# Three operations of a joined attention loop moved within their engines' queues

**Trace summary.** The page is one execution under the profiler, slowest core; times in us unless marked ns, Lnnn a source line. Parts: engine busy times, 40 slices in busy tenths (PEclk is TensorE's granted clock), DMA queues, the critical chain, the costliest instruction groups (busy, mean ns, idle before and its releaser), DMA issues. The chain is left out here.

```text
span 1687.2 us, 37344 instructions
## 1 busy us (share of the span) xinstructions
PE 1524.9 (90%) x13646; PEld 1338.7 (79%) x13646; DVE 945.6 (56%) x1754; ACT 798.3 (47%) x1578; POOL 296.2 (18%) x492
## 2 busy tenths in 40 slices
PE   6999979999989999899999999977776769999896
PEld 6999937777767777599999999955555559999895
DVE  5776154554555455555777635345555547777631
ACT  5775235665555555643444423145445435444431
POOL 1331024333354333200000001041121100000000
PEclk7999979999989999989999999987999969999998
DMA  7445262345543433525555657364344315555640
GB/s 168 145 147 160 94 152 52 78 86 100 99 103 69 81 79 80 131 82 145 149 149 154 174 125 220 125 210 160 102 154 141 112 59 144 144 142 148 158 122 31
DMA packets 285311, 209.84 MB, mean 124 GB/s; under 512 B 29231, under 2 KB 277071, under 8 KB 284768
## 3 DMA queue, kind: packets, MB, share of 16 engines
q1 hardware_dynamic: 275926, 176.32, 40.3%
q0 software_dynamic: 9248, 31.80, 6.6%
q10 hardware_dynamic: 42, 0.44, 0.1%
HBM read 185.67 MB, written 22.85 MB: 124 GB/s over the span
## 5 line engine op out<-in xcount | busy, mean ns | idle before, releaser
L621 PE MATMUL psum<-h_rounded,weights_low 128*128 128x320 f32 x1248 | 391.5, 314 | 1.5 <-DVE weights_low L597 1.5
L623 PE MATMUL psum<-h_rounded,weights_high 128*128 128x320 f32 x1248 | 386.6, 310 | 0.0
L622 PE MATMUL psum<-weighted_x_low,weights_high 128*128 128x320 f32 x864 | 266.5, 308 | 0.0
L621 PEld LDWEIGHTS psum<-h_rounded,weights_low 128*128 128x128 f32 x1248 | 234.9, 188 | 4.8 <-DVE weights_low L597 1.8
L597 DVE TENSOR_TENSOR weights_low<-sbuf_resident,weights_high 128x2048 fp32r<-128x2048 f32 x90 | 205.7, 2287 | 54.1 <-ACT weights_high L582 54.1
L623 PEld LDWEIGHTS psum<-h_rounded,weights_high 128*128 128x128 f32 x1248 | 234.6, 188 | 0.0
L582 ACT CAST weights_high<-sbuf_resident 128x2048 fp32r<-128x2048 f32 x90 | 170.2, 1893 | 95.0 <-PE psum L623 63.7
L1190 ACT COPY sbuf_resident<-psum 64x256 f32<-64x256 f32 x256 | 108.5, 424 | 163.0 <-PE psum L1129 160.7
L622 PEld LDWEIGHTS psum<-weighted_x_low,weights_high 128*128 128x128 f32 x864 | 165.3, 191 | 0.2
L696 DVE SCALAR_TENSOR_TENSOR sbuf_stages<-sbuf_stages,sbuf_resident 128x344 f32<-128x344 f32 (+1 forms) x184 | 105.5, 573 | 56.0 <-ACT sbuf_stages L678 52.1
L678 ACT ACTIVATE sbuf_stages<-sbuf_stages,sbuf_resident 128x336 f32<-128x336 f32 (+1 forms) x76 | 44.2, 581 | 165.0 <-DVE sbuf_stages L1852 164.0
(11 more groups left out here) (442 smaller groups left out, 3113.4 us busy)
## 6 DMA issues: line engine op xcount, KB each, us to landing
sbuf_resident<-in_ffn_w_up_dram SPq DMA_DIRECT2D x88, 512.0 KB, 4.9
sbuf_resident<-in_gdn_w_in_dram SPq DMA_DIRECT2D x48, 512.0 KB, 4.7
sbuf_resident<-in_ffn_w_down_dram SPq DMA_DIRECT2D x32, 704.0 KB, 5.7
sbuf_resident<-in_cache_nsa_kv_dram SPq DMA_DIRECT2D x256, 64.0 KB
sbuf_stages<-in_state_gdn_s_dram POOLq DMA_DIRECT2D x16, 512.0 KB, 9.0
out_gdn_s_sample_dram<-sbuf_stages SPq DMA_DIRECT2D x16, 512.0 KB, 3.8
sbuf_resident<-in_gdn_w_out_dram SPq DMA_DIRECT2D x16, 512.0 KB, 5.5
sbuf_stages<-in_cache_nsa_kv_dram POOLq DMA_DIRECT2D x64, 128.0 KB, 3.5
```

The costliest lines, as they stand in the source:

```text
L621: pe.matmul(out, w_lo, x_hi_tile, start=first, stop=False)
L622: pe.matmul(out, w_hi, x_lo_tile, start=False, stop=False)
L623: return pe.matmul(out, w_hi, x_hi_tile, start=False, stop=last)
```

**Timings so far.**

- median of 3 runs: 1698.88 us (1698.84 to 1702.28)
- the profiled execution: time, span: 1689.01 us, 1687.2 us
- TensorE busy, whole span: 1524.9 us (90%)
- VectorE busy, whole span: 945.6 us (56%)
- ScalarE busy, whole span: 798.3 us (47%)
- pass from 1199.80 to 1230.60 us: TensorE, VectorE, ScalarE busy: 21.79, 17.80, 14.96 us of 30.80
- granted TensorE clock in that pass: 0.94

**Reference program.**

```python
s = einsum('bqgrd,bngd->bgrqn', q_b, cmp_k) * scale - slopes * dist
p_cmp = masked_softmax(s, dist >= 0)            # compressed keys; rows with no valid entry give zeros
o_cmp = einsum('bgrqn,bngd->bqgrd', p_cmp, cmp_v)
imp = einsum('bgrqn,nj->bgqj', p_cmp, overlap)  # importance of each block of 64 positions
_, idx = lax.top_k(imp, top_n)                  # 8 blocks
p_sel = masked_softmax(scores of the selected blocks)
p_win = masked_softmax(scores of the last 512 positions)
o = gate_b[..., 0:1] * o_cmp + gate_b[..., 1:2] * o_sel + gate_b[..., 2:3] * o_win
```

**Change tried.** In ScalarE's queue, the copies of the next sequence's queries and compressed keys and the copy of key group t0 come before the window exponential instead of after it, while the copy of t1 stays after it. Further on, the copy of key group t3 comes after the copy of the second unit's turned weights (`p1`) instead of before it. In VectorE's queue, the validity product `pv` comes before the penalty and the selected maximum instead of after them; the list of steps follows.

```diff
-  dve=steps("mixed_dve", [..., "ssel", "ssn", "spen", "msel", "pv",
+  dve=steps("mixed_dve", [..., "ssel", "ssn", "pv", "spen", "msel",
@@ act_mixed_part
                 done.then_inc(as_.sem, as_.step("ea"))
-                act.wait_ge(ds.sem, ds.count("mwin", i))
-                act.activation(sw, sw, ACT.Exp, bias=mx[:, 2:3], accum_out=sm[:, 2:3]).then_inc(as_.sem, as_.step("ewin"))
                 if not last:
                     act.wait_ge(ps.sem, ps.count("sel", i))
                     act_take_q(act, it)
                     act_turn_keys(act, 0, it)
+                act.wait_ge(ds.sem, ds.count("mwin", i))
+                act.activation(sw, sw, ACT.Exp, bias=mx[:, 2:3], accum_out=sm[:, 2:3]).then_inc(as_.sem, as_.step("ewin"))
+                if not last:
                     act_turn_keys(act, 1, it)
                 act.wait_ge(ps.sem, ps.count("ptw", i))
...
                 done.then_inc(as_.sem, as_.step("eb"))
-                if not last:
-                    act_turn_keys(act, 3, it)
                 act.wait_ge(ps.sem, ps.count("tb", i))
                 act.copy(p1, psum[:, P_BANK[0]:P_BANK[1] + 1, :]).then_inc(as_.sem, as_.step("p1"))
                 if not last:
+                    act_turn_keys(act, 3, it)
                     act_take_pair(act, it).then_inc(as_.sem, as_.step("q"))
@@ dve_mixed_part
                 dve.tensor_tensor(ss[:, PAST:], psum[:, Y_BANK, 64:64 + TS], new, ALU.add).then_inc(ds.sem, ds.step("ssn"))
+                dve.wait_ge(as_.sem, as_.count("ea", i))
+                dve.tensor_tensor(sc_p, sc_p, table("cvalid").unsqueeze(1).to_broadcast([P, 2, 2 * PCMP]), ALU.mult).then_inc(ds.sem, ds.step("pv"))
                 dve.wait_ge(ds.sem, ds.count("ssn", i))
...
                 dve.tensor_reduce(mx[:, 1:2], ss, AX.X, ALU.max, negate=True).then_inc(ds.sem, ds.step("msel"))
-                dve.wait_ge(as_.sem, as_.count("ea", i))
-                dve.tensor_tensor(sc_p, sc_p, table("cvalid").unsqueeze(1).to_broadcast([P, 2, 2 * PCMP]), ALU.mult).then_inc(ds.sem, ds.step("pv"))
                 dve.reciprocal(sm_p[:, :, 0:4], sm_p[:, :, 0:4]).then_inc(ds.sem, ds.step("inva"))
```

More of the change, by code:

```diff
@@ L2228, in nsa_stages @@
                      act=steps("mixed_act", ["ea", "ewin", "ptw", "esel", "p0", "pc", "pts", "eb", "p1", "q"], lag=True),
-                     dve=steps("mixed_dve", ["s00", "s01", "sc0", "sc1", "m0", "mc", "swin", "swn", "mwin", "ssel", "ssn", "spen", "msel", "pv",
+                     dve=steps("mixed_dve", ["s00", "s01", "sc0", "sc1", "m0", "mc", "swin", "swn", "mwin", "ssel", "ssn", "pv", "spen", "msel",
                                              "inva", "ca", "ptn", "mula", "reda", "s10", "s11", "m1", "inv", "c", "invb", "cb", "mul", "red",
```

**Effect.** New time over old: 0.9951, so close to no change.

The kernel after takes 1684.96 us (median of 22 runs, 1679.63 to 1692.63). In the same comparison the kernel before takes 1694.53 us (22 runs). The ratio is 0.9951 with a 95% interval of 0.9933 to 0.9968: 8.3 us less by the ratio (0.0049 x 1694.53; 5.4 to 11.4 us by its interval), 9.6 us by the medians. Two of the 22 executions of the kernel before took 3400.08 and 7973.48 us and are left out of the ratio. The spread from run to run is larger than the gain: the kernel after ranges over 13 us, the other 20 executions of the kernel before over 20 us (1684.37 to 1704.25).

What follows compares the result with a forecast made beforehand. A pass of the attention loop was taken to last as long as its chain of hand-overs between TensorE, ScalarE and VectorE. 7 x (0.76 + 0.92) = 11.8 us off 1698.9 gave 1687.1; with key loss, 1687.5 us was predicted, 1683 to 1694.

Steps and rivals of the forecast that it cites:

- The first term: Second unit's weight copy ahead of the fourth key copy on ScalarE: weights start 0.92 us earlier in each of seven passes.
- the second: First key copy ahead of the window exponential on ScalarE: following key turns move 0.76 us earlier in each of seven passes.
- the loss to the keys: TensorE's wait for the next sequence's keys in a shorter pass: expected to take back 1 or 2 us at most.
- The weight copy's term: Second unit's turned weights on ScalarE, copied before the fourth key group: 0.92 us earlier in each of seven passes.
- The key copy's term: First key copy on ScalarE, with the exponential running under the turn: 0.76 us saved in each of seven passes.
- the slack: Time left for the next keys to land before TensorE needs them: about 2 us in a typical pass.
- The way to slower: Earlier key requests collide with value loads: TensorE waits another 2.9 us in seven passes, 20.3 us, giving 1707 us; slower 0.04.

**Why the prediction was right in size, and partly by luck.**

**The main cause.** The gain comes from the copy of the second unit's turned weights, which was moved ahead of the copy of the fourth key group. Moved alone, it made the kernel 8.4 us faster (1686.6 against 1694.96 us, ratio 0.9935, interval 0.9908 to 0.9963), as much as the whole change (0.9951, 0.9933 to 0.9968). The copy of the first key group, moved alone, gave 5.5 us (0.9969, 0.9943 to 0.9994), which the times don't tell clearly from the whole either; but the loop took 261.7 us with it alone and 258.3 to 264.8 us in three traces of before, against 256.7 us with the weight copy alone. The prediction added up 6.4 us for the weight copy and 5.3 us for the copy of the first key group, 11.8 us in all, expected the next keys to take back 1 or 2 us at most, and gave 1687.5 us. The kernel after measured 1684.96 against 1694.53 us: 9.6 us less by the medians, 8.3 us by the ratio.

**Where luck came in.** The first term held, the second came to nothing, and the loss to the keys was put too low. The total came near all the same, since the weight copy alone measured 8.4 us where 6.4 us were counted, a difference that its interval (6.3 to 15.6 us) doesn't tell from chance. The range of 1683 to 1694 us had also been reckoned from an earlier median of before, 1698.9 us; from 1694.53 us the same sum gives 1682.7 us, just below it.

**The weight copy's term held in size.** It was 0.92 us in each of seven passes, for the time that ScalarE let the turned weights wait. From the end of the weights' turns to the start of the products TensorE took 2.0 or 2.4 us in all 42 passes of the six traces without the move, with nothing in it but the fourth key turn, and 1.1 us in all 35 passes of the five traces with it. A pass lasted 31.8 us on average over those 42 passes, and 30.8 us over the 21 passes that have the move and request the key pages as before.

The clock is part of this, which the sum left out, but not as a plain gain. In the traces without the move the last window key turn of a pass ran at the lower granted clock in 21 of 42 passes (1.11 us or more instead of 0.66 us), in those with it in 0 of 35. Those 21 passes lasted 33.0 us on average (30.4 to 35.9), the other 21 lasted 30.6 us (29.6 to 31.7). So a pass with the move is no shorter than an ordinary pass without it; what is gone is the long passes. For with the move the lower clock comes elsewhere: the weights' turns took 1.4 to 2.0 us instead of 1.09 us in 23 of 35 passes, against 16 of 42 without it, and the first key turn ran at the lower clock in 11 of the 21 passes that request the pages as before, against none of 42. The mean granted clock of the whole loop was 0.83 to 0.87 with the move and 0.81 to 0.87 without. The Trainium skill, "TensorE: Matmul & The Clock Gate", Part 1, says that the default state is throttled and that activity releases the throttle; the traces agree in that the first key turn of one pass of after, which had waited 2.96 us for its pages, took 1.12 us instead of 0.66 us. That the gap ahead of the products tips the clock at the end of the pass is not shown: after the 2.0 us gap 6 passes ended at the lower clock and 21 at the full one, and in all 15 passes with the 2.4 us gap, which ended at the lower clock, the fourth key turn within the gap already ran at it.

**The key copy's term came to nothing, and the loss to the keys was put too low.** Moving the first key copy ahead of the window exponential was counted at 0.76 us a pass, 5.3 us. Alone it gave 5.5 us. Beside the weight copy it gives nothing: the loop took 256.7 us with the weight copy alone, and 257.9 and 253.1 us with all the moves. The prediction had named the cause, a wait for the next sequence's key pages, and called it worth 1 or 2 us, from about 2 us of slack in a pass. TensorE's wait for these pages rose from 7.8 us to 24.8 us, and the transfer came onto the chain that ended last. ScalarE's waits for the first key turn, over seven passes, add up to 0.7 to 1.0 us in three traces of before, 1.8 us with the weight copy alone, and 6.0 and 4.6 us in two traces of after. In one pass of before the first key turn was done at 1204.80, 3.04 us ahead of ScalarE's copy at 1207.84. Against that stand, in a pass of after:

- 0.92 + 0.76 = 1.68 us, by which the two moves themselves ask for the keys sooner;
- 1.37 us, since the pages take longer from the first request to the first turn, 10.66 us (1187.46 to 1198.12) instead of 9.29 us (1194.85 to 1204.14);
- 0.41 us, since the fourth key turn, which frees the pages, ended 0.85 us instead of 0.44 us after the turns ahead of it, at the lower clock;
- 0.46 us, since after a wait of 2.96 us the first key turn itself ran at the lower clock, 1.12 us instead of 0.66 us.

That is 3.92 us against 3.04 us, so ScalarE should wait 0.88 us for the key turn; the trace has 0.83 us. The step that failed is therefore the slack: it was weighed against the transfer as it was before, while the moves use 1.68 us of it and a later, longer transfer and the clock another 2.24 us. And a late key copy now costs more than it did, since the window exponential stands behind it.

The early request shows that the late keys took this term. The first four key pages were requested after the third key turn instead of the fourth, and the first key turn waited for these four alone; then nothing waits for keys any more. The kernel with all moves then took 1681.28 us against 1694.96 us (ratio 0.9912, 0.9889 to 0.9935), close to the 0.9904 that the two moves make if they are multiplied, and its loop 246.3 us. With the key copy put back behind the exponential the loop took 253.0 us, 6.7 us more, and the ratio was 0.9956 (0.9933 to 0.9978). The same early request in the kernel before gave nothing that can be told from noise (0.998, 0.9947 to 1.0012).

**The validity product.** Its move on VectorE was counted as nothing, and alone it measured 0.9994 (0.9971 to 1.0016).

**The way to slower.** The prediction's way to a slower kernel had TensorE waiting another 2.9 us for keys in each pass, which would outweigh the gain. The added wait was (24.8 - 7.8) / 7 = 2.4 us a pass, near that. It did not make the kernel slower, because most of it lies in time in which TensorE would have waited for ScalarE anyway; ScalarE itself waited 0.7 to 0.9 us a pass.

**What stays open.** The loop is 5.7 us shorter (255.5 us, mean of two traces, against 261.2 us, mean of three), the whole 9.6 us. In the traces the rest stands ahead of the loop, where the code is the same: the first key turn of the loop comes at 1118.4 and 1118.9 us in the two traces of after, and between 1121.4 and 1127.9 us in the nine others, some of which have the same moves (1124.5 us with the weight copy alone, 1126.5 us with all moves and the early pages). No order of kernels follows from that, so chance is the likeliest reason, but two traces can't settle it. What sets the place at which the lower clock comes in a pass is open too. Why the pages take longer was not isolated either; with the weight copy alone they took 9.8 to 11.2 us. In the pass of after the two window loads, 512 KB each, start sooner after the first page request (3.3 and 5.0 us instead of 4.6 and 5.7 us), and so may share the DMA engines with more of it. By the Trainium skill, "DMA: Bandwidth & Descriptors", Queues, rings and completion order, an engine takes turns between the queues it has work for; that would fit, and no run here shows it.

**What to carry to other kernels.**

When work that feeds the end of a pass is brought forward, ask what the same pass requests for the next one, and compare its slack with the sum of all the moves: a transfer that is released by a step within the pass doesn't get faster when the pass does. Moves that are each worth their price can cancel when both draw on the same slack, which only running each alone, and then both with the slack restored, will show. And a clock read at one point of a pass is not the clock of the loop: here the lower clock left the end of the pass and came back elsewhere in it.

**What the runs showed of the hardware.**

The same kernel's loop took 258.3, 264.8 and 260.5 us in three traces, so that one trace of each kernel could put the gain in the wrong place: in the first pair the loops differed by 0.4 us. The lower clock at the end of a pass was ordinary, in 21 of 42 passes without the weight copy's move, and absent there in all 35 passes with it, while the mean granted clock of the loop was much the same, 0.81 to 0.87 without the move and 0.83 to 0.87 with it. In two traces of after the eight key pages, 128 KB each, took 9.3 to 11.5 us from the first request to the first key turn, the loop's first pass apart, where they took 9.2 to 9.8 us in the passes of before that waited for them.
